# Order of the token blocks of the linear attention heads against dense value and gate tiles on TensorE

**Trace summary.** How to read it: one execution, slowest core, us unless ns; L and a number is a source line. 1 busy time by engine, 2 the same in 40 slices (tenths; PEclk the granted TensorE clock), 3 DMA queues, 4 the chain that set the end, 5 groups by cost and what they waited for, 6 DMA issues and landing times.

```text
span 2564.3 us, 32282 instructions
## 1 busy us (share of the span) xinstructions
PE 2543.3 (99%) x12681; PEld 2130.6 (83%) x12681; DVE 1390.7 (54%) x2139; ACT 977.4 (38%) x1254; POOL 78.3 (3%) x61
## 2 busy tenths in 40 slices
PE   8999999999999999999999999999999999999999
PEld 7888888987877888888888888899878778888887
DVE  5887437745255558532268852386442646553323
ACT  4222226644256452222242222356442654422212
POOL 0000001300000000000000000041000000000000
PEclk9999999999999999999999999999999999999999
DMA  8775232223241247322347732232221423242221
GB/s 270 259 233 170 99 115 78 67 74 99 66 113 59 76 145 240 107 98 86 128 142 235 229 131 99 82 95 83 89 84 59 106 66 116 98 131 98 98 89 76
DMA packets 260548, 307.16 MB, mean 120 GB/s; under 512 B 18087, under 2 KB 233515, under 8 KB 260436
## 3 DMA queue, kind: packets, MB, share of 16 engines
q1 hardware_dynamic: 259460, 304.69, 36.9%
q10 hardware_dynamic: 976, 0.89, 0.1%
HBM read 303.44 MB, written 2.45 MB: 119 GB/s over the span
## 4 chain that ended last, share of the span: by engine, by line
PE 97%; DVE 1%; SPq 1%; DMA 1%; issue 0%; ACT 0%; DVEq 0%; ACTq 0%
PE psum L651 29%; PE psum L653 28%; PE psum L652 28%; PE psum L923 1%; PE psum L925 1%; PE psum L924 1%; PE psum L1107 1%; PE psum L671 1%; PE psum L1123 1%; PE psum L1087 1%; PE psum L989 1%; DMA first_ada_w<-in_w_ada 1%; PE psum L1005 1%; PE psum L805 1%; PE psum L1070 0%; SPq L575 0%
## 5 line engine op out<-in xcount | busy, mean ns | idle before, releaser
L651 PE MATMUL psum<-u_hi,w_both_hi 128*128 128x512 f32 (+1 forms) x2064 | 793.7, 385 | 0.7 <-DVE u_lo L1873 0.7
L653 PE MATMUL psum<-u_hi,w_both_lo 128*128 128x512 f32 (+1 forms) x2064 | 783.9, 380 | 0.0
L652 PE MATMUL psum<-u_lo,w_both_hi 128*128 128x512 f32 (+1 forms) x2064 | 783.0, 379 | 0.0
L1846 DVE TENSOR_TENSOR w_both_lo<-raw,w_both_hi 128x2048 fp32r<-128x2048 f32 x180 | 413.0, 2295 | 496.8 <-ACT w_both_hi L1307 495.9
L1307 ACT ACTIVATE w_both_hi<-raw 128x2048 fp32r<-128x2048 f32 x180 | 342.2, 1901 | 606.9 <-PE psum L653 606.8
L651 PEld LDWEIGHTS psum<-u_hi,w_both_hi 128*128 128x128 f32 x2064 | 388.3, 188 | 80.3 <-issue 8.4
L653 PEld LDWEIGHTS psum<-u_hi,w_both_lo 128*128 128x128 f32 x2064 | 388.1, 188 | 74.4
L652 PEld LDWEIGHTS psum<-u_lo,w_both_hi 128*128 128x128 f32 x2064 | 388.6, 188 | 70.2
L1839 DVE SCALAR_TENSOR_TENSOR ada_acc<-ada_w,cond,ada_acc 128x256 f32<-128x256 f32 x448 | 217.3, 485 | 16.0
L651 PE MATMUL psum<-w_both_hi,g_hi 128*128 128x512 f32 x576 | 224.1, 389 | 0.0
L652 PE MATMUL psum<-w_both_lo,g_hi 128*128 128x512 f32 x576 | 224.1, 389 | 0.0
(11 more groups left out here) (378 smaller groups left out, 3253.3 us busy)
## 6 DMA issues: line engine op xcount, KB each, us to landing
raw<-in_ffn_w_up SPq DMA_DIRECT2D x88, 1024.0 KB, 5.0
ada_w<-in_w_ada SPq DMA_DIRECT2D x64, 1024.0 KB, 5.0
raw<-in_w_in SPq DMA_DIRECT2D x52, 1024.0 KB, 5.1
raw<-in_ffn_w_down SPq DMA_DIRECT2D x44, 1024.0 KB, 4.9
raw<-in_w_branch SPq DMA_DIRECT2D x12, 1024.0 KB, 5.0
first_ada_w<-in_w_ada SPq DMA_DIRECT2D x8, 1024.0 KB, 13.3
raw<-in_w_out SPq DMA_DIRECT2D x8, 1024.0 KB, 4.9
raw<-in_s_w_glu SPq DMA_DIRECT2D x4, 1024.0 KB, 5.0
```

The costliest lines, as they stand in the source:

```text
L651: pe.matmul(dst, hi, rhi, start=first, stop=False)
L652: pe.matmul(dst, hi, rlo, start=False, stop=False)
L653: return pe.matmul(dst, lo, rhi, start=False, stop=last)
L1846: v.tensor_tensor(w_lo[s][:, :], raw[s][:, :], w_hi[s][:, :].bitcast(F32), SUB).then_inc(lo_split[s].sem, 1)
```

**Timings so far.**

| | before |
|---|---|
| median of 3 runs | 2563.78 us (2563.49 to 2567.34) |
| the profiled execution, own time | 2566.06 us |
| its span in the trace | 2564.3 us, 32282 instructions |
| TensorE matmul busy | 2543.3 us (99%), 12681 instructions |
| TensorE weight load busy | 2130.6 us (83%) |
| VectorE busy | 1390.7 us (54%) |
| ScalarE busy | 977.4 us (38%) |
| DMA | 307.16 MB, mean 120 GB/s |
| granted TensorE clock | 0.999 |

**Task.**

```python
proj = u @ w_in          # gives g_q, g_k, g_v, ..., d_q, d_k, d_v, s_u, gate_logits
# linear attention, one head, chunks n of 64 tokens
att = where(causal, q_dec @ k_dec.T, 0)
o = att @ v + q_dec @ s_prev                 # within the chunk, and from the state before it
o = o * rsqrt(mean(o * o) + EPS)             # over the 128 value channels of the head
y_gla = o * norm_g * silu(r)
# differential attention
a = softmax(logits)[0] - lam * softmax(logits)[1]
y_diff = norm(a @ d_v)
merged = sum(sigmoid(gate_logits[i]) * (y[i] @ w_branch[i]) for i in range(3))
```

**Change tried.** The four calls of `gla_out` of a head stand one behind the other, with no dense part between them. `head_ms` of the head before follows them (it stood behind the second block's dense part, for heads 1 and 2 and, in the last loop, behind the second part of `gg0`). The value tile comes behind that in two halves of 8 steps, with the scores of the head after next between them; it was in four parts of 3 steps and one of 4. The first gate tile, which was in four parts of 2, is whole. The instructions themselves are the same.

```diff
                     for b in range(TB):
                         gla_out(L, hd, b)
-                        value_tile(L, name, k, 3 * b, 3 * b + 3)
-                        if hd and b == 1:
-                            head_ms(L, hd - 1, 6 + (hd - 1) % 2)
+                    if hd:
+                        head_ms(L, hd - 1, 6 + (hd - 1) % 2)
+                    value_tile(L, name, k, 0, KT)
                     if hd + 2 < GLA_HEADS:
                         gla_scores(L, hd + 2)
-                    value_tile(L, name, k, 3 * TB)
+                    value_tile(L, name, k, KT)
                 for b in range(TB):
                     gla_out(L, 3, b)
-                    chunk_tile(L, "gg0", 0, None, part=(2 * b, 2 * b + 2))
-                    if b == 1:
-                        head_ms(L, 2, 6)
+                head_ms(L, 2, 6)
+                chunk_tile(L, "gg0", 0)
                 chunk_tile(L, "gg0", 1, None, part=(0, 3))
                 head_ms(L, 3, 7)
                 chunk_tile(L, "gg0", 1, None, part=(3, KT))
```

**Predicted.** The prediction took TensorE to bound the kernel (busy 99% of the span). With boundaries summing to 0 us and no new wait, it forecast 2563.7 us, range 2560.5 to 2567 us.

**After the run.** About level: a run takes 0.33% more time than it did.

The change made the kernel slower by 0.3%: 2572.2 us, the median of 14 runs (2567.88 to 2581.17), against 2564.54 us before (2563.28 to 2567.34). The ratio is 1.0033, with a 95% interval from 1.0025 to 1.0041. The runs also spread much wider, over 13.3 us instead of 4.1 us.

What follows compares the result with a forecast made beforehand.

Steps and rivals of the forecast that it cites:

- The bound: Whole kernel: TensorE, busy 99% of the span, bounds it; only gaps in its stream or a new wait can act.
- The price of a boundary: 24 inner block boundaries: the 0.1 us loss moves from dense matmul to `att` product, sum 0 us; otherwise 2.4 us.
- No new wait: TensorE: no new wait expected, as scores stand a whole tile ahead and VectorE idled 4.94 us before keeping mean squares.
- the strongest way to slower: Eight rows of sparse matmuls, some 4 us each, halve the granted clock: about 8 times 4 us, near 2595 us; slower 0.08.

Runs made afterwards that it cites:

- the two pairs: Changed kernel with dense work (6 value-tile or 4 gate-tile steps) between second and third block, scores back behind 12 value-tile steps: 2567.92 us, ratio 1.0011.
- the pairs with the mean squares apart: Like the two pairs, but with the mean squares moved 3 value-tile steps (2 of the gate tile) behind the second pair: 2564.3 us, ratio 1.0000.

**Why the prediction was wrong.**

**Main cause.** Standing in a row, the four blocks, with the mean squares behind them in six of the eight rows, make 3.7 to 4.5 us of small matmuls without dense work. In two or three of the eight rows of a traced run, TensorE's granted clock fell from 2.4 to 1.2 GHz as the row ended or within 2 us behind it. What stands behind, mostly the dense tile, then runs at half speed: its matmuls follow at 0.21 us instead of 0.12 us, for 3.4 or 6.8 us, which cost about 1.5 and 3.1 us in the two falls of one trace. The kernel went from 2564.54 to 2572.2 us, and its runs had a mean clock of 0.992 to 0.998 where the kernel before had 0.999 or 1.000. With two blocks, dense work, two blocks, more dense work and only then the mean squares, the kernel kept its clock and took 2564.3 us against 2564.06 us for the kernel before on the same chip, where the changed kernel took 2575.98 us.

**The bound was right.** The prediction said that TensorE bounds the kernel and that only gaps in its stream, or a wait, could move the time. TensorE is busy for 99% of the span in both kernels. But that list of ways was one short: the same matmuls can run at a lower clock, which the busy share does not show.

**The price of a boundary was right.** The prediction said that the 0.1 us lost when the array turns from 64 rows back to 128 moves from the dense matmul to the `att` product, sum 0 us. A block in the row takes 1.00 us, as 0.90 us and the 0.1 us behind it before, and heads whose clock held took the same time in both kernels (10.80 and 10.40 us). With 16 of the 24 touching boundaries kept, the time was that of the kernel before.

**No new wait: right.** The prediction expected no new wait on TensorE. In the trace the clamped scores of head 3 were ready 11.9 us before its first block and the mean squares kept 5.5 us before it, and the list of TensorE's waits has no line in this stretch.

**The step that failed** is the clock. The prediction's sum held nothing for it and came to 0 us; measured were 7.7 us between the medians. Over all runs with a recorded clock 0.001 of mean clock is worth 2.06 us; from 0.9996 (mean of 44 runs of the kernel before) to 0.9956 (mean of 14 of the changed one) that makes an estimate of 8.2 us, which is the whole loss. The prediction named a fall to half as the strongest way to slower and set it aside because "nothing in the page shows such a fall". The page is of the kernel before, where each block of 0.9 us had about 1.2 us of dense work behind it and the clock was whole; it could not show what happens without that work. The way was also mis-sized: it took all eight rows at half speed, each at its own 4 us, and came to 2595 us. In the two traces of the changed kernel a fall comes in two and in three of the eight rows, at or just behind their end, and it is mostly the dense tile behind that pays. So 2572.2 us lay between 2563.7 us and 2595 us and outside the range, which ended at 2567 us.

**What sets the clock off.** The loss shrank as dense work came back between the small matmuls. By medians, the four blocks without the mean squares behind them still lost 5.5 us (2569.34 against 2563.86 us), the two pairs 4.1 us, one dense step between any two blocks 2.7 us, the pairs with the mean squares apart 0.2 us (2564.3 against 2564.06 us). The two pairs and the one dense step are not told apart by the runs (ratios 1.0011 and 1.0010, each known to about 0.001). The clock says the same: its mean lay below 0.999 in all 14 runs of the changed kernel, in all 10 with four blocks and no mean squares, in 8 of 10 with two pairs, in 5 of 10 with one dense step, in none of 10 with the pairs and the mean squares apart, and in none of 44 of the kernel before. The longest unbroken run of small matmuls is not the measure by itself: 1.8 us with thin dense work around it still saw falls, 1.8 us (in the kernel before) and 1.9 us with more around it saw none. Scores placed in the row as well did not add to the time (2571.24 us), against the forecast. How much dense work has to stand where is left open, and so is what decides, from run to run, which rows are hit.

**What to carry to other kernels.**

Where TensorE is the bound, small matmuls placed between dense tiles are not free to be gathered: spread them, with enough dense work between any two groups. Here 1.2 us or more of dense work between blocks of 0.9 us held the clock; one step between them, 0.5 us of a value tile and 0.8 us of a gate tile, did not always, and the fall in its trace came in the row with the 0.8 us steps. One-column reductions (the mean squares here) belong to the small matmuls: taking them away from the end of a pair of blocks was what ended the falls there, though behind dense work and ahead of one block they did no harm in the kernel before. After a reordering that leaves every instruction the same, compare the granted clock by stage and by run before looking for waits, because a busy share of 99% looks the same at either clock. A spread of runs that grows (here from 4.1 to 13.3 us) is the first sign, and the clock beside each run's time shows whether it is this.

**What was not expected of the hardware.**

The clock fell in a stretch in which the profile counts TensorE as busy without a gap (14.80 of 14.80 us, 13.71 us of weight loads), so busy time as recorded, with modelled ends, does not show whether the clock will hold. A stretch of 4 us of small matmuls cost most in the work behind it: in the traces of the changed kernel the fall begins as the row ends, or within 2 us behind it, and lasts 3.4 or 6.8 us. And two traces of one and the same kernel had the falls at different heads.
